# Reordering one branch product, the last head split, the closing scaling and the gain copies in a three-mixer transformer block

## The edit

In unit 7 the first half of branch A's product is put ahead of the unit's first key projection. The step `ot` of branch B comes ahead of the last slot of branch C's product. At the end y is multiplied by the gain as soon as it is there, and the scaling by the reciprocal root is done by VectorE for one half and by ScalarE for the other, into a tile of its own. The copies of the gain row out of PSUM come ahead of tile 1's statistics, not right behind tile 0's. Both tables are written anew, with the same slots in the same order at other steps.

```diff
@@ make_steps
+        if u == 7:
+            s += g[0:2]
+            g = [None, None] + g[2:]
         s += [("k", u + 1, 0)]
         if before is not None:
             s += [("pv", u - 1, 0)] + ([("t", u - 1, 1)] if b == C else [])
-        s += [("k", u + 1, 1)] + g[0:1]
+        s += [("k", u + 1, 1)] + (g[0:1] if u != 7 else [])
         if before in (C, B):
             s += [("pv", u - 1, 1)]
-        s += g[1:2] + [("sc", u)] + ([("mix", u)] if b == A else [])
+        s += (g[1:2] if u != 7 else []) + [("sc", u)] + ([("mix", u)] if b == A else [])
...
-    s += [("t", last, 0)] + spare[5:6] + [("t", last, 1), ("pv", last, 0)] + spare[6:7] + [("pv", last, 1)] + spare[7:8] + [("ot", B)]
+    s += [("t", last, 0)] + spare[5:6] + [("t", last, 1), ("pv", last, 0)] + spare[6:7] + [("pv", last, 1), ("ot", B)] + spare[7:8]
...
@@ sync
-            for h in range(2):
-                sp.wait_ge(final_done, h + 1)
+            for h, finished in enumerate((final_done, final_last)):
+                sp.wait_ge(finished, 1)
                 cols = slice(h * HALF, (h + 1) * HALF)
-                sp.dma_start(out[:, cols], y[:, cols]).then_inc(stored, 16)
+                sp.dma_start(out[:, cols], result[:, cols]).then_inc(stored, 16)
@@ scalar, at the end
+            act.wait_ge(x1_gain_done, 4)
+            act.wait_ge(end_rstd_done, 2)
+            nc.scalar.activation(result[:, HALF:D], x1_gained[:, HALF:D], ACT.Copy, scale=end_rstd[:, 1:2]).then_inc(final_last, 1)
@@ vector, at the start
             normalise(0)
-            for h in range(2):
-                nc.vector.tensor_copy(gain_mix[:, h * HALF:(h + 1) * HALF], bank(2 + h)).then_inc(gain_copied, 1)
...
                 elif kind == "stat":
+                    if step[1] == 1:
+                        for h in range(2):
+                            nc.vector.tensor_copy(gain_mix[:, h * HALF:(h + 1) * HALF], bank(2 + h)).then_inc(gain_copied, 1)
                     take_mean(step[1])
                     normalise(step[1])
@@ vector, at the end
                 nc.vector.tensor_tensor(y[:, cols], bank(2 + h), x1[:, cols], ALU.add).then_inc(y_done, 1)
+                dve.wait_ge(y_done, h + 1)
+                nc.vector.tensor_tensor(x1_gained[:, cols], y[:, cols], gain_end[:, cols], ALU.mult).then_inc(x1_gain_done, 1)
...
-            for h in range(2):
-                cols = slice(h * HALF, (h + 1) * HALF)
-                nc.vector.scalar_tensor_tensor(out=y[:, cols], in0=y[:, cols], scalar=end_rstd[:, 1:2], in1=gain_end[:, cols],
-                                               op0=ALU.mult, op1=ALU.mult).then_inc(final_done, 1)
+            dve.sem_inc(end_rstd_done, 1)
+            nc.vector.tensor_scalar(result[:, 0:HALF], x1_gained[:, 0:HALF], end_rstd[:, 1:2], None, ALU.mult).then_inc(final_done, 1)
```

More of the change, by code:

```diff
@@ L222 @@
 HIGHS_AFTER = (
[L223 to L230, removed]
@@ L231 @@
-    (("gu", 7, 3), 2), (("th", 7), 4), (("gu", 8, 3), 2), (("th", 8), 1), (("gu", 9, 3), 6), (("th", 9), 1), (("gu", 10, 3), 1),
+    (("start",), 2), (("ht", 0), 1), (("stat", 1), 1), (("stat", 5), 1), (("stat", 6), 2), (("v", A, 7), 1), (("forget", 0), 2), (("f_log",), 1),
+    (("ke", 0, 1), 1), (("f_turn",), 2), (("t", 0, 0), 2), (("pv", 0, 0), 1), (("sc", 2), 1), (("ke", 4, 1), 2), (("t", 3, 0), 3), (("tq", C), 1),
+    (("v", C, 1), 1), (("t", 4, 0), 2), (("t", 4, 1), 1), (("gate", 0, 3), 1), (("t", 5, 0), 1), (("t", 5, 1), 4), (("sc", 6), 2),
@@ L232 @@
+    (("gate", 1, 3), 1), (("t", 6, 0), 1), (("t", 6, 1), 2), (("pv", 6, 1), 1), (("t", 7, 0), 1), (("t", 7, 1), 1), (("pv", 7, 1), 9),
+    (("v", B, 7), 1), (("t", 8, 0), 2), (("pv", 8, 0), 4), (("pv", 8, 1), 1), (("ke", 10, 1), 1), (("t", 9, 1), 1), (("pv", 9, 0), 2),
+    (("t", 10, 0), 1), (("t", 10, 1), 1), (("pv", 10, 1), 1), (("t", 11, 0), 2), (("t", 11, 1), 1), (("pv", 11, 1), 1), (("ot", B), 6),
[3 rows of a table added]
 )
 LOWS_AFTER = (
-    (("start",), 1), (("ht", 0), 2), (("stat", 1), 1), (("v", A, 7), 1), (("forget", 0), 3), (("forget", 1), 1), (("f_abs",), 2), (("t", 0, 0), 1),
@@ L235 @@
[L235 to L238, removed]
@@ L239 @@
-    (("t", 10, 0), 1), (("t", 10, 1), 1), (("norm", 11), 2), (("br", C, 0, 1), 1), (("t", 11, 1), 1), (("pv", 11, 0), 1), (("ot", B), 4),
-    (("br", B, 0, 1), 1), (("mt", 0), 1), (("br", B, 1, 1), 1), (("out", 0, 0), 1), (("mt", 1), 3), (("out", 0, 3), 1), (("ht2", 0), 1),
[3 rows of a table removed]
+    (("start",), 1), (("ht", 0), 2), (("stat", 1), 1), (("stat", 5), 1), (("ht", 7), 1), (("forget", 0), 4), (("f_abs",), 1), (("pv", 0, 0), 1),
+    (("pv", 1, 0), 1), (("t", 2, 0), 2), (("pv", 2, 0), 1), (("ke", 4, 0), 1), (("ke", 4, 1), 1), (("t", 3, 0), 3), (("pv", 3, 0), 2),
@@ new lines @@
+    (("v", C, 5), 1), (("ot", A), 1), (("t", 4, 0), 2), (("t", 4, 1), 1), (("t", 5, 0), 1), (("t", 5, 1), 3), (("ke", 7, 0), 2), (("norm", 6), 2),
+    (("br", A, 0, 1), 1), (("t", 6, 1), 1), (("br", A, 1, 1), 1), (("t", 7, 0), 2), (("t", 7, 1), 4), (("v", B, 5), 2), (("v", B, 6), 3),
+    (("v", B, 7), 3), (("t", 8, 0), 2), (("pv", 8, 0), 1), (("norm", 9), 1), (("t", 9, 0), 1), (("ke", 10, 1), 2), (("t", 9, 1), 1),
+    (("pv", 9, 1), 1), (("norm", 10), 1), (("t", 10, 0), 1), (("t", 10, 1), 1), (("pv", 10, 1), 1), (("norm", 11), 1), (("br", C, 0, 1), 1),
@@ L244 @@
+    (("pv", 11, 0), 1), (("pv", 11, 1), 1), (("ot", B), 1), (("br", C, 1, 1), 2), (("br", B, 0, 1), 1), (("br", B, 1, 1), 3), (("mt", 1), 3),
[3 rows of a table added]
 )
@@ L397, in build @@
     hid, silu = at("hid", [P, 2, FF_W], F32, k_at + 12288), at("silu", [P, 2, FF_W], F32, k_at + 14336)
-    y = at("y", [P, D], F32, v_at + 7 * tile_bytes)
+    y, result = at("y", [P, D], F32, v_at + 7 * tile_bytes), at("result", [P, D], F32, h_hi_at + 3 * tile_bytes)
     a_cuts = [(0, 512), (512, 1024), (1024, A_VEC + 1)]
@@ L435, in build @@
             sem(n) for n in ("end_squared", "end_mean_done", "end_root_done", "end_rstd_done"))
-        silu_done, hid_done, down_ready, y_done, final_done, stored = (
-            sem(n) for n in ("silu_done", "hid_done", "down_ready", "y_done", "final_done", "stored"))
+        silu_done, hid_done, down_ready, y_done, final_done, final_last, stored = (
+            sem(n) for n in ("silu_done", "hid_done", "down_ready", "y_done", "final_done", "final_last", "stored"))
         def bank(n, width=HALF, rows=P):
```

## The computation

```python
h = _rmsnorm(x, norm_mix_g[l])
proj = h @ w_in[l]
a_q, a_k, a_v, b_q, b_k, b_v, c_q, c_k, c_v, c_f, gates = jnp.split(proj, splits, axis=-1)
# A: differential attention, 4 heads; B: band attention, 8 heads; C: forgetting attention, 8 heads
...
merged = (g[:, :, 0] * (o_a @ w_br_a[l])
          + g[:, :, 1] * (o_b @ w_br_b[l])
          + g[:, :, 2] * (o_c @ w_br_c[l]))
x = x + merged @ w_out[l]
h = _rmsnorm(x, norm_ffn_g[l])
gt, up = jnp.split(h @ w_gate_up[l], 2, axis=-1)
x = x + (jax.nn.silu(gt) * up) @ w_down[l]
return _rmsnorm(x, final_norm_g)
```

## The kernel as it stood

| what | value |
|---|---|
| median of 3 runs | 538.37 us (538.03 to 539.45) |
| profiled execution | 538.37 us; span of its slowest core 536.0 us |
| spans of the eight cores | 532.2 to 536.0 us |
| TensorE busy | 497.4 us, 93% |
| VectorE busy | 380.8 us, 71% |
| ScalarE busy | 293.1 us, 55% |
| GpSimd busy | 26.5 us, 5% |
| chain that ended last | TensorE 69%, VectorE 14%, DMA 7%, ScalarE 5% |
| TensorE's longest waits | 5.6 us at the start, 4.1 for o_lo, 8.2 in nine for k_stack |

### Profiler output for the unedited kernel

The page is one execution under the profiler, slowest core; times in us unless marked ns, Lnnn a source line. Parts: engine busy times, 40 slices in busy tenths (PEclk is TensorE's granted clock), DMA queues, the critical chain, the costliest instruction groups (busy, mean ns, idle before and its releaser), DMA issues.

```text
span 536.0 us, 6584 instructions; the slowest of 8 cores (532.2 to 536.0 us)
## 1 busy us (share of the span) xinstructions
PE 497.4 (93%) x2389; PEld 405.9 (76%) x2389; DVE 380.8 (71%) x590; ACT 293.1 (55%) x454; POOL 26.5 (5%) x23
## 2 busy tenths in 40 slices
PE   3999999989999999999987999999996999999994
PEld 2768868767787888887866888899874777888873
DVE  5775366856677352457688656379999999898985
ACT  5564436455433711347448461267566768777773
POOL 0000020011100000000000300021130000000000
PEclk9999999989999999999999899999997999999998
DMA  8960065132217000537373750579589899999981
GB/s 235 278 234 5 0 184 169 39 82 78 64 35 256 1 0 1 172 128 224 101 234 129 203 195 0 162 241 243 173 272 316 275 325 321 349 331 329 326 288 40
DMA packets 27688, 94.36 MB, mean 176 GB/s; under 512 B 4365, under 2 KB 4749, under 8 KB 27146
## 3 DMA queue, kind: packets, MB, share of 16 engines
q1 hardware_dynamic: 25232, 84.90, 49.4%
q10 hardware_dynamic: 2426, 9.06, 6.3%
HBM read 93.35 MB, written 0.60 MB: 175 GB/s over the span
## 4 chain that ended last, share of the span: by engine, by line
PE 69%; DVE 14%; DMA 7%; ACT 5%; issue 3%; POOL 1%; ACTq 0%; DVEq 0%; SPq 0%; POOLq 0%
PE ps L1204 20%; PE ps L1205 19%; PE ps L1206 19%; DMA w_raw<-in_weights 5%; PE ps L1249 4%; DVE probs L1061 3%; DVE w_lo L925 2%; PE ps L1389 2%; ACT w_hi L638 2%; DMA bias<-vec_b_scratch 2%; ACT probs L788 2%; DVE k_stack L1043 1%; DVE k_stack L1042 1%; PE ps L1360 1%; DVE probs L1076 1%
## 5 line engine op out<-in xcount | busy, mean ns | idle before, releaser
L925 DVE TENSOR_TENSOR w_lo<-w_raw,w_hi 128x1024 fp32r<-128x1024 f32 x146 | 173.7, 1229 | 14.7 <-ACT w_hi L638 12.9
L638 ACT ACTIVATE w_hi<-w_raw 128x1024 fp32r<-128x1024 f32 x146 | 147.7, 1054 | 21.8 <-DMA w_raw<-in_weights 21.5
L1204 PE MATMUL ps<-w_hi,h_hi 128*128 128x512 f32 x328 | 131.5, 401 | 2.9 <-DVE h_lo L934 2.1
L1206 PE MATMUL ps<-w_hi,h_lo 128*128 128x512 f32 x328 | 128.7, 392 | 0.0
L1205 PE MATMUL ps<-w_lo,h_hi 128*128 128x512 f32 x328 | 128.5, 392 | 0.0
L1204 PE MATMUL ps<-h_hi,w_hi 128*128 128x512 f32 (+2 forms) x192 | 72.5, 377 | 4.3 <-DVE k_stack L1043 4.3
L1204 PEld LDWEIGHTS ps<-w_hi,h_hi 128*128 128x128 f32 x328 | 62.0, 189 | 17.4 <-DVE h_lo L934 4.0
L1206 PEld LDWEIGHTS ps<-w_hi,h_lo 128*128 128x128 f32 x328 | 61.9, 189 | 13.4
L1205 PEld LDWEIGHTS ps<-w_lo,h_hi 128*128 128x128 f32 x328 | 62.2, 190 | 11.5
L1205 PE MATMUL ps<-h_lo,w_hi 128*128 128x512 f32 (+2 forms) x192 | 70.6, 368 | 0.0
L1206 PE MATMUL ps<-h_hi,w_lo 128*128 128x512 f32 (+2 forms) x192 | 70.4, 367 | 0.0
(11 more groups left out here) (200 smaller groups left out, 642.0 us busy)
## 6 DMA issues: line engine op xcount, KB each, us to landing
w_raw<-in_weights SPq DMA_DIRECT2D x146, 512.0 KB, 7.5
x_all<-in_x SPq DMA_DIRECT2D x8, 512.0 KB, 10.8
bias<-neg_c_scratch ACTq DMA_DIRECT2D x4, 1024.0 KB, 6.7
bias<-vec_b_scratch ACTq DMA_DIRECT2D x4, 640.0 KB, 8.4
bias<-vec_a_scratch ACTq DMA_DIRECT2D x4, 512.0 KB, 4.3
key_mask<-in_mask SPq DMA_DIRECT2D x1, 512.0 KB
key_mask_band<-in_mask SPq DMA_DIRECT2D x1, 512.0 KB, 4.8
x_own<-in_x SPq DMA_DIRECT2D x1, 512.0 KB, 6.9
```

The costliest lines, as they stand in the source:

```text
L638: nc.scalar.activation(w_hi[r][:, :], w_raw[r][:, :], ACT.Copy).then_inc(w_high[r], 1)
L925: nc.vector.tensor_tensor(w_lo[r][:, :], w_raw[r][:, :], w_hi[r][:, :].bitcast(F32), ALU.subtract).then_inc(w_low[r], 1)
L1204: nc.tensor.matmul(out, s_hi, m_hi, start=first, stop=False)
L1206: return nc.tensor.matmul(out, s_lo, m_hi, start=False, stop=last)
```

## Timing with the edit

Change in run time: -1.0%.

The changed kernel takes 533.61 us (median of 4, 533.02 to 533.90); the kernel before took 538.91 us in the same comparison (4 runs, 538.03 to 540.79). The ratio is 0.9896, 95% interval 0.9879 to 0.9913: 5.3 us faster.

A forecast was written before the change was run, and what follows sets the result against it. TensorE, busy for 93% of the span, was taken to set the pace, so gains come from its waits. Sum: 538.4 - 5.7 (unit 7) - 0.5 (o_lo) - 0.7 (closing) + 1.0 (start) = 532.5 us, range 529.0 to 536.3.

The forecast's parts named there:

- the largest term: Unit 7, branch A's product: moving its first half ahead of the unit was to save 5.7 us net.
- all four smaller terms: Wait for o_lo 0.5 us off, closing scaling 0.7 off, gain row copies at the start 1.0 lost, reordered splits zero.
- The main cause: Unit 7: the second half's accumulator bank, shared with the key projection ahead, is emptied late; 5.7 us net to gain.
- the slow matmuls behind it: Unit 7, second half's twelve matmuls: 5.25 us against 2.74 at usual spacing; 2.5 us counted off.
- the scores wait: Unit 7, given back: the scores were to wait some 0.5 us for the previous value product to be read.
- the 0.9 forecast for the next key projection: Unit 7, given back: the next key projection needs the bank that frees at about 293.57, some 0.9 us.
- the reordered weight splits: Weight splits placed anew by the two tables: counted as zero us.
- The lead at the last split: Wait of 4.10 us for o_lo: it ends about 1.4 earlier, transfers take most back, 0.5 us counted.
- The start's loss of 1.0 us: Start: gain row copies, 1.28 us, move in front of tile 1's statistics; about 1.0 us lost.
- The close: End of the kernel: closing scaling, 1.42 us for two halves, becomes one on each of two engines; 0.7 us off.
- The way in which it could have ended slower: Unit 7: weight slots needed some 7 us earlier come late, TensorE stands, then runs slowly: 540 us; slower given 0.05.

## Afterwards

### Why the prediction was right, and where its terms were wrong

The forecast was 532.5 us with a range of 529.0 to 536.3; the kernel took 533.61. Direction and size held, because the largest term held; all four smaller terms missed, one loss was not foreseen, and these errors partly cancelled. That the forecast came within 1.1 us is in part luck.

**The main cause was named rightly and sized nearly so.** The forecast said that the second half of branch A's product waits for the accumulator bank of the key projection ahead of it, that this wait and the slow matmuls behind it go when the first half leads the unit, and that 5.7 us net come of it. The stretch around unit 7, from the turn of unit 6's first map to unit 8's third key projection, fell from 23.0 to 16.9 us, by 6.1: the waits of 3.49 and 1.09 us went, the scores wait 0.35 where 0.5 was forecast, and the 0.9 forecast for the next key projection did not come. With this move alone undone, the first half lying again between the unit's key and value products, the changed kernel took 541.13 us where the kernel before took 541.49 and 543.17 on the same chip: the rest of the change gains little without the move. That it is the bank was shown by exchanging the banks of the two products in the kernel before, with no step moved, which gives the same order of banks as the move: the stretch fell from 23.0 to 19.0, so the bank accounts for 4.0 of the 6.1 us. The place at the head of the unit gives another 1.4 (17.6 with the move alone and the old tables), since it covers the wait for unit 7's keys (1.93 us with the banks exchanged) that the new bank order opens. The last 0.7 come with the new tables of the weight splits: the scores' wait is 1.08 us with the old ones and 0.35 with the new.

Part of the 6.1 was the clock. Behind the wait of 3.49 us the kernel before had its product run at a granted 0.50 (1.2 GHz) and take 5.25 us on its slowest core; after the change it runs at 1.00. From its first start to its last end the product fell from 5.0 to 3.0 us by the median of the cores, so 2.0 where the forecast counted 2.5. The Trainium skill, in "TensorE: Matmul & The Clock Gate", What's actually happening, has a throttled default state that activity releases. The two granted levels agree with this trace; that the lower one follows such a wait held on seven of eight cores.

**Counting the reordered weight splits as zero was wrong, in both directions.** They cost 2.0 us early by the median of the cores (37.4 to 39.4 between the forget products and unit 2), and 2.1 when put alone into the kernel before, whose median span grew by 1.4. In the traces that is longer waiting and the clock: TensorE waits 2.02 us for unit 0's probabilities on the slowest core where it waited 0.92, and 1.51 for the bank of the forget product, and unit 2's first key products took 3.5 to 4.6 us and not 3.0 on five of eight cores (on two before), at a granted 0.62 from 114 to 118 us on the slowest; on the three others the stretch took 37.5 to 37.8 us, hardly longer than before. But the tables also let the move's gain through. With the move alone and the old tables, VectorE made three weight remainders ahead of reading the product's second half, TensorE stood 2.0 to 3.4 us for that bank, and of 5.4 us saved 3.9 went back at once. With the old tables in the changed kernel the time was 539.03 us, against 541.49 and 543.17 before on that chip. Which entries of the tables make the early stretch slow was not tried.

**A give-back of 1.3 us behind unit 7 was not foreseen.** The stretch there grew from 16.5 to 17.9. GpSimd adds a mask to unit 8's bias; in the new order this falls on two of VectorE's weight remainders, which on the slowest core take 2.6 us each and not 1.2 (on the four odd cores one of the two takes 2.1 to 2.3, the other 1.2). With the additions left out the stretch took 16.6; the time did not show it (534.78 us, on another chip). The Trainium skill, in "SBUF — State Buffer", Who interferes with whom, says that a VectorE instruction with two SBUF inputs contends with a GpSimd instruction that reads SBUF, and calls the lock on the shared ports exclusive. The trace agrees: the first addition starts 0.03 us ahead of the first split and takes 1.57 us, while that split takes 2.62; the second addition, begun while the first split runs, takes 2.54, and the second split 2.58.

**The lead at the last split was mis-sized.** The forecast had o_lo, the remainder of branch B's head outputs, end 1.4 us earlier, and then had the transfers take most of it back, leaving 0.5. The wait did fall from 4.10 to 2.66, but by luck of two effects: the new tables alone raise it to 5.36, since they put a weight remainder of 1.23 us behind the two merge operations, and the moved step passes this remainder too and takes 2.7 off. The transfers did not take the lead back. The split's stretch, from the end of branch C's product to the end of the first half of B's, fell from 9.0 to 7.2, and all the time from there to the end of the last product from 122.3 to 120.4. With the split behind the last slot of branch C's product again the wait was 5.38 us, the stretch 10.0, and the time 538.50 and 538.63, against 534.50 with the split moved on the same chip; 2.6 of these 4 us lie in branch B's product. A DMA share of 0.9 and more was read as a limit, while TensorE had waited only 0.6 us for weights in the whole span.

**The start's loss of 1.0 us was read from one core.** The forecast had the copies of the gain row delay tile 1, whose turn TensorE reached without a wait. On the profiled core TensorE's matmuls went from 0.43 us apart to 0.23 at 16.3 us, and it came to tile 1's turn at 18.57, so any delay of tile 1 seemed to count. On the seven other cores that change came between 16.9 and 19.2 us and the turn at 19.2 to 20.1, about when the delayed tile is ready (19.5 on the changed kernel's slowest core, 18.22 + 1.28). By the median of the cores the second value tile ends 0.1 us later in the changed kernel's trace. Over all ten traces it ends at 27.4 to 28.0 us with the copies in the old place and at 27.8 to 28.7 in the new (medians 27.8 and 28.3), so the loss is less than forecast, and between 0.1 and some 0.5 us it is not settled.

**The close gave 0.2 us and not 0.7.** The closing scaling of two halves by VectorE became one operation on VectorE and one on ScalarE. The two do run side by side, 0.49 and 0.72 us in place of 1.42. But they start 0.15 us behind the reciprocal root and not 0.03, ScalarE's takes 0.72 by itself, and the two stores are still issued one behind the other (0.82 us), so the close, from the last product's end on, went from 6.96 to 6.74.

The way in which it could have ended slower, with the moved half standing for its weights, did not come about: that half started at 279.57 us with no wait, and with the old tables, too, unit 7's stretch was no longer than 17.6 us.

### What to carry to other kernels

When products share two accumulator banks by turns, the order of their first steps decides who waits for whose evacuation: write down, for each long wait, which earlier product holds the bank, and try another order (or bank) ahead of making any engine faster. A wait that goes on the pacing engine moves everything behind it against the off-path engines, so the tables that place their work have to be moved with it: here at least half of the gain hung on that. Read slack from all cores, not from the one that the page shows.

### What the runs showed of the hardware that was not expected

The same wait can be followed by either clock. In the kernel before all eight cores waited 3.49 us in unit 7; on core 2 the product behind it took 3.00 us from its first start to its last end, on the others 4.43 to 5.46; core 2 in the timeline:

```profile
293.49 0.47 PE L1204 MATMUL ps<-w_hi,o_hi 128*128 128x512 f32 x1 [3.49 <-DVE k_stack L1043]
...
296.33 0.28 PE L1204 MATMUL ps<-h_hi,w_hi 128*128 128x256 f32 x1
```

And the shorter wait at the last split, 2.66 us, was followed by a slowed product (4.37 to 4.61 us) on six of eight cores of the changed kernel, and on one of eight in the kernel with the gain copies and the closing scaling as before. Busy times by stretch on core 2 of the changed kernel show the clock there:

```profile
407.60:411.00 3.40, 3.35 (x9) 2.70 (x10) 3.30 (x4) 3.40 (x4) 0.00 (x0) 0.56 0.98 318
```

So the part of a saving that lies in the clock is best given as a median over the cores, and one core's trace says little about it.
